# Mean squares of the norms in four column groups, four chunks at a time, in a two-layer diffusion backbone

**Trace summary.** The page is one execution under the profiler, slowest core; times in us unless marked ns, Lnnn a source line. Parts: engine busy times, 40 slices in busy tenths (PEclk is TensorE's granted clock), DMA queues, the critical chain, the costliest instruction groups (busy, mean ns, idle before and its releaser), DMA issues.

```text
span 5613.4 us, 57357 instructions
## 1 busy us (share of the span) xinstructions
PE 4447.6 (79%) x19168; PEld 2455.9 (44%) x19168; DVE 3051.5 (54%) x8176; ACT 1241.3 (22%) x3643; POOL 2763.0 (49%) x2566
## 2 busy tenths in 40 slices
PE   7989798889997887997855558999788889655555
PEld 4467643433585344653411115558533455311111
DVE  0211767776217776556676542431677655777643
ACT  1321222333212321112211112540133211111111
POOL 0000466666304655666677770000366466777776
PEclk9889898888998888998977888999888999877778
DMA  5544799988747878999999992114688799999999
GB/s 189 189 153 142 282 367 340 335 311 331 253 137 279 324 286 304 379 398 358 356 390 369 394 389 83 55 39 154 221 310 318 278 366 399 391 391 391 362 403 353
DMA packets 464130, 1651.73 MB, mean 294 GB/s; under 512 B 51168, under 2 KB 57440, under 8 KB 463840
## 3 DMA queue, kind: packets, MB, share of 16 engines
q0 software_dynamic: 368640, 1342.34, 63.2%
q1 hardware_dynamic: 95200, 305.73, 15.2%
HBM read 1645.77 MB, written 2.10 MB: 294 GB/s over the span
## 4 chain that ended last, share of the span: by engine, by line
PE 50%; POOL 15%; DVE 13%; DMA 11%; issue 7%; ACT 3%; SPq 0%; DVEq 0%; POOLq 0%; ACTq 0%; PEldq 0%
PE banks L647 16%; PE banks L925 10%; DMA vb<-in_peer_v_dram,idx 8%; POOL vb L1446 8%; POOL ub L1435 7%; DVE ub L1386 5%; PE banks L736 4%; PE banks L663 3%; PE banks L773 3%; PE banks L835 3%; PE banks L812 2%; PE banks L758 2%; PE banks L823 1%; DMA ub<-in_peer_u_dram,idx 1%; PE banks L715 1%
## 5 line engine op out<-in xcount | busy, mean ns | idle before, releaser
L1435 POOL DMA_INDIRECT ub<-in_peer_u_dram,idx x1280 | 1424.1, 1113 | 2270.7 <-DVE idx L1374 1375.1
L925 PE MATMUL banks<-vb,dg 128*64 128x512 f32 x5120 | 1571.7, 741 | 695.7 <-DMA vb<-in_peer_v_dram,idx 626.4
L1386 DVE CUSTOM_DVE_ANT_0 ub<-ub,h2cur 128x1024 f32<-128x1024 f32 x1280 | 1529.6, 1223 | 611.1 <-DMA ub<-in_peer_u_dram,idx 485.9
L1446 POOL DMA_INDIRECT vb<-in_peer_v_dram,idx x1280 | 1338.3, 1046 | 561.0 <-issue 342.5
L925 PEld LDWEIGHTS banks<-vb,dg 128*64 128x64 f32 x5120 | 406.7, 160 | 1596.1 <-issue 1336.4
L647 PE MATMUL banks<-region,wring 128*128 128x256 f32 x3840 | 882.2, 390 | 35.8 <-ACT region L989 25.3
L647 PEld LDWEIGHTS banks<-region,wring 128*128 128x128 f32 x3840 | 738.7, 195 | 215.8 <-issue 104.9
L1135 ACT ACTIVATE dg<-consts,wgt 128x64 f32<-128x64 f32 x1280 | 358.4, 337 | 836.5 <-PE banks L925 425.3
L647 PE MATMUL banks<-h2T,wring 128*128 128x256 f32 x1280 | 316.9, 406 | 21.1 <-ACT h2T L989 21.1
L1329 DVE SCALAR_TENSOR_TENSOR region<-region,banks 128x256 f32<-128x256 f32 x120 | 50.5, 421 | 486.0 <-PE banks L647 485.9
L736 PE MATMUL banks<-region,wring 128*128 128x256 f32 (+1 forms) x1056 | 260.7, 404 | 48.0 <-ACT region L989 48.0
(11 more groups left out here) (146 smaller groups left out, 4004.9 us busy)
## 6 DMA issues: line engine op xcount, KB each, us to landing
wring<-w_gate_dram SPq DMA_DIRECT2D x120, 512.0 KB, 5.0
wring<-w_mod_dram SPq DMA_DIRECT2D x96, 512.0 KB, 4.6
wring<-w_pq_dram SPq DMA_DIRECT2D x80, 512.0 KB, 5.4
wring<-w_branch_dram SPq DMA_DIRECT2D x60, 512.0 KB, 3.6
wring<-w_out_dram SPq DMA_DIRECT2D x40, 512.0 KB, 4.7
ub<-in_peer_u_dram,idx POOLq DMA_INDIRECT x1280, 6.6
vb<-in_peer_v_dram,idx POOLq DMA_INDIRECT x1280, 6.6
region<-in_na_rpb_dram SPq DMA_DIRECT2D x64, 256.0 KB, 3.0
```

Source lines behind the costliest of these rows:

```text
L925: ins = nc.tensor.matmul(bank(ACC[a])[64 * g:64 * g + 64, :], dg[:, n % DG_RING, :], vb[:, n % V_RING, a * 512:(a + 1) * 512], start=first ...
L1386: nc.vector.tensor_tensor_reduce(out=ub[:, n % U_RING, :], in0=ub[:, n % U_RING, :], in1=h2cur[:, g, :], scale=1.0, scalar=0.0, op0=ALU.mu ...
L1435: pool.indirect_dma_start(ub[:, n % U_RING, :], None, u_rows, bass.IndirectOffsetOnAxis(ap=idx[:, u % IDX_RING, j:j + 1], axis=0)).then_in ...
L1446: pool.indirect_dma_start(vb[:, n % V_RING, :], None, v_rows, bass.IndirectOffsetOnAxis(ap=idx[:, u % IDX_RING, j:j + 1], axis=0)).then_in ...
```

**Starting point.**

| what | value |
|---|---|
| median of 3 runs | 5595.64 us |
| profiled execution, its time / its span | 5615.22 / 5613.4 us |
| busy share PE, PEld, DVE, ACT, POOL | 79%, 44%, 54%, 22%, 49% |
| mean granted TensorE clock | 0.867 |
| chain that ended last: PE, POOL, DVE, DMA, issue | 50%, 15%, 13%, 11%, 7% |
| of it L773 (spread), L758 (stat) | 3%, 2% |
| PE busy on L758 / on L773 | 127.72 us (420 instructions) / 187.23 us (588) |
| DMA share 3360 to 3500, 3500 to 3640, 3640 to 3780 us | 0.29, 0.20, 0.09 |
| DMA share 1120 to 1260, 1260 to 1400, 1820 to 1960, 4060 to 4200 us | 0.84, 0.89, 0.88, 0.86 |

**Task.**

```python
def rms_norm(x, g):
    y = x * rsqrt(mean(x * x, axis=-1, keepdims=True) + EPS)
    return y * g

# per layer (2 layers), context stream of 256 tokens, latent stream of 512 tokens, all float32:
naq, nak, nav, cq, ckv, kr, uv, gate = split(h @ w_in, IN_SPLITS, axis=-1)
q, k = rms_norm(split_heads(naq, 8), na_g_q), rms_norm(split_heads(nak, 8), na_g_k)    # 64 features a head
q2 = split_heads(rms_norm(cq, mla_g_cq) @ mla_w_uq, 8)                                 # 96 features a head
qn, qr = rms_norm(q2[..., :64], mla_g_qn), rms_norm(q2[..., 64:], mla_g_qr)
kv = rms_norm(ckv, mla_g_ckv)
kn = rms_norm(split_heads(kv @ mla_w_uk, 8), mla_g_kn)
krr = rms_norm(kr, mla_g_kr)
...   # three attention and gating branches, gated merge, residual
...   # PEER layer: top-k of product keys, then rows of peer_u and peer_v gathered by expert
```

**Patch.** The chunks of a batch are dealt over four groups (`it["group"]`, the chunk's number modulo 4; the second chunk of `cq` shares the group of the first, since both add into one row). The `stat` matmuls of four chunks are issued one behind another, each with its output in the 32 columns of its own group, so that the held bank now has up to 128 rows in use. The squares have 8 buffers where they had 3. Root and reciprocal run over all groups in use, and the `spread` matmuls read the 32 rows of their chunk's group, so that successive chunks use different row groups.

```diff
-        sq = at3(E + 2304, 3, N)
+        sq = at3(E, 8, N)
...
         def run_batch(l, s, name, items, cost, between=None):
+            done = 0
             for i, it in enumerate(items):
...
+                if it["key"][2:] == ("cq", 1):
+                    it["group"] = items[i - 1]["group"]
+                else:
+                    it["group"] = i % 4
                 emit(("raw", l, name, i), cost)
-                if i:
-                    emit(("stat", l, name, i - 1))
-            emit(("stat", l, name, len(items) - 1))
+                if i - done == 4:
+                    emit(("stat", l, name, done, i))
+                    done = i
+            emit(("stat", l, name, done, len(items)))
             emit(("root", l, name))
...
                 elif op == "stat":
-                    cnt["sq"] += 1
+                    cnt["sq"] += i1 - i0
                     pe.wait_ge(sq_ready, cnt["sq"])
-                    ins = nc.tensor.matmul(bank(cnt["held"])[0:32, 0:N], sel[q0:q1, off:off + 32],
-                                           sq[q0:q1, i % 3, :], start=(i == 0), stop=(i == len(items) - 1),
-                                           skip_group_check=True)
+                    for i in range(i0, i1):
+                        it, g = items[i], groups[i]
...
+                        ins = nc.tensor.matmul(bank(cnt["held"])[32 * g:32 * g + 32, 0:N], sel[q0:q1, off:off + 32],
+                                               sq[q0:q1, i % 8, :], start=(i == groups.index(g)),
+                                               stop=(g not in groups[i + 1:]), tile_position=(q0, 32 * g), skip_group_check=True)
...
+                    g0 = 32 * it["group"]
                     for p0, p1, row in it["spread"]:
-                        ins = nc.tensor.matmul(bk[p0:p1, 0:N], ident[0:32, row:row + 1].broadcast_to([32, p1 - p0]),
-                                               rs[0:32, :], start=True, stop=True, tile_position=(0, p0))
+                        ins = nc.tensor.matmul(bk[p0:p1, 0:N], ident[g0:g0 + 32, g0 + row:g0 + row + 1].broadcast_to([32, p1 - p0]),
+                                               rs[g0:g0 + 32, :], start=True, stop=True, tile_position=(g0, p0))
...
-                    frees(nc.scalar.activation(rs[0:32, :], bk[0:32, 0:N], ACT.Sqrt, bias=epsc[0:32, 0:1]), key)
+                    rows = 32 * (max(it["group"] for it in batches[(l, name)]) + 1)
+                    frees(nc.scalar.activation(rs[0:rows, :], bk[0:rows, 0:N], ACT.Sqrt, bias=epsc[0:rows, 0:1]), key)
...
-                    link(nc.vector.reciprocal(rs[0:32, :], rs[0:32, :]))
+                    link(nc.vector.reciprocal(rs[0:rows, :], rs[0:rows, :]))
```

More of the change, by code:

```diff
@@ L750, in _ @@
                 elif op == "stat":
-                    _, l, name, i = step
+                    _, l, name, i0, i1 = step
                     items = batches[(l, name)]
-                    it = items[i]
-                    cnt["sq"] += 1
+                    groups = [it["group"] for it in items]
+                    cnt["sq"] += i1 - i0
                     pe.wait_ge(sq_ready, cnt["sq"])
-                    which, q0, q1 = it["pick"][0]
-                    off = which - it["row"]
-                    ins = nc.tensor.matmul(bank(cnt["held"])[0:32, 0:N], sel[q0:q1, off:off + 32],
-                                           sq[q0:q1, i % 3, :], start=(i == 0), stop=(i == len(items) - 1),
-                                           skip_group_check=True)
-                    if i == len(items) - 1:
+                    for i in range(i0, i1):
+                        it, g = items[i], groups[i]
+                        which, q0, q1 = it["pick"][0]
+                        off = which - it["row"]
+                        ins = nc.tensor.matmul(bank(cnt["held"])[32 * g:32 * g + 32, 0:N], sel[q0:q1, off:off + 32],
+                                               sq[q0:q1, i % 8, :], start=(i == groups.index(g)),
+                                               stop=(g not in groups[i + 1:]), tile_position=(q0, 32 * g), skip_group_check=True)
+                    if i1 == len(items):
                         fills(ins, (l, name, "stat"))
@@ L998, in _ @@
                     bk = whole(act, key)
-                    nc.scalar.activation(sq[p0:p1, i % 3, :], bk[p0:p1, 0:N], ACT.Square).then_inc(sq_ready, 1)
+                    nc.scalar.activation(sq[p0:p1, i % 8, :], bk[p0:p1, 0:N], ACT.Square).then_inc(sq_ready, 1)
                     frees(nc.scalar.activation(it["dest"], bk[p0:p1, 0:N], ACT.Copy, scale=gain_of[l][p0:p1, g:g + 1]), key)
```

**Forecast.** TensorE was taken to set the pace in the batches of norms. Mean squares (70 to 80 us) and key spreads (40) gave 115 us gross, 73 net after gathers and dots: from 5596 to 5523 us, between 5478 and 5572.

**Effect.** Run time went down by 1.6%.

The changed kernel takes 5508.11 us, the median of 4 runs (5498.03 to 5530.74), beside 5600.07 us for the kernel before on the same chip (5584.25 to 5610.14). The ratio is 0.9836, with a 95% interval from 0.981 to 0.9863, so it is 77 to 106 us faster, and most likely 92.

A forecast was written before the change was run, and what follows sets the result against it.

The forecast's parts named there:

- TensorE sets the pace of keys, at 1.12 us, until ScalarE does, at about 0.75 us: Batches of norms: keys follow every 1.12 us on TensorE; sped up, they run into ScalarE's 0.75 us and gain 0.35 us.
- Four mean squares take about 0.8 us instead of 2.4: Batches of norms: four mean squares issued behind one another take about 0.8 us, not 2.4, gaining near 0.4 us a chunk.
- The mean squares bring 70 to 80 us: Projection and mean-square part of the norm batches: the gain over 210 chunks is 70 to 80 us.
- The spreads of keys fall from 0.88 us to VectorE's 0.45, a gain of 40 us: Spreads of keys: changing row groups let weights load while a matmul streams, so VectorE bounds keys at 0.45 us; 40 us.
- The gathers take back half of what lies outside 3360 to 3780 us: Outside that DMA-idle stretch, gathers and VectorE's dots take back half of 85 us; inside, about 30 us counts fully.
- a change of row group that drains the array: Spreads: each of 588 instructions takes 0.44 us, 257 us instead of 187; about 5620 us; slower by over 0.3%: chance 0.04.

**Why the prediction was right in its direction and range, and wrong in two steps.**

**The main cause.** The kernel went from 5600.07 to 5508.11 us because TensorE, which set the pace in the batches of norms, got through them sooner. The one profiled execution of each kernel, 117 us apart, shows where: the stretches from the first square of a batch to its root gave 64 us, the spreads 38 us. With the mean squares as changed and the spreads issued group by group, so that successive ones share a row group, the kernel took 5546.86 us, 65 us under before (52 to 79 by the interval of its ratio). With the row groups in turn and the mean squares one at a time it took 5578.23 us, 29 us under (16 to 41). The two make 94 us, and the whole change was measured at 92; with intervals this wide the fit of the two figures is partly chance.

**TensorE sets the pace of keys, at 1.12 us, until ScalarE does, at about 0.75 us.** Right where there are no gathers: a key takes 0.73 us after the change, and what TensorE waits for is the square.

**Four mean squares take about 0.8 us instead of 2.4.** Right, a little too dear: 0.64 us. The Trainium skill, in "TensorE: Matmul & The Clock Gate", Part 3 on packing small matmuls, says that matmuls in different tiles of the array run concurrently; the trace agrees, with eight instructions of 388 ns each in 0.64 us.

**The mean squares bring 70 to 80 us.** Slightly too high: 64 us in the profiled pair. The prediction saw one gain where there are two. With four at a time but all in one column group the kernel took 5575.69 us and its stretches up to the root were 28 us shorter than before; the four column groups took off the other 36. A price for each mean square (0.61 us before, 0.18 forecast, 0.16 measured) holds both, since a change between projection and mean square also costs TensorE time: in one column group, eight instructions one behind another took 1.84 us to the start of the next projection, 0.46 us a mean square, where one between two projections took 0.55 us.

**The spreads of keys fall from 0.88 us to VectorE's 0.45, a gain of 40 us.** The size was right, 38 us in the pair at 0.50 us a key, but the reason failed. The prediction took 0.44 us an instruction as what it costs to stay in one place of the array, with weight loads uncovered, and expected the row group to hide the loads. In fact TensorE stood at its lower clock there: over the spreads of that batch the granted clock was 0.59, and over those of its keys 0.50. The trace of the kernel before has the same instructions, 32 rows in one place, at both clocks: 14 of them took 6.23 us at a granted clock of 0.50 and 3.23 us at 1.00, so 0.44 and 0.23 us each. With the spreads contracting over all 128 rows, in one place of the array, the clock stayed at 1.00 over that batch's spreads and an instruction took 0.23 us. What the row groups do is let several spreads stream at once, so that even at 1.2 GHz the 22 instructions of keys take 5.50 us instead of 9.64 and VectorE is the limit; issued group by group, with the same rows and sizes, they went back to 0.4 us each. VectorE was rightly named as the limit; that the row groups brought the spreads there for another reason than the one given is luck.

The Trainium skill's page "TensorE: Matmul & The Clock Gate", Part 3 on packing small matmuls, states that a weight load overlaps with running matmuls only where their row groups differ, which is what the prediction leaned towards. The traces here do not agree with it: at a granted clock of 1.00, instructions of 256 columns in one place took 0.23 us each, and instructions of 512 columns (seven in 3.17 us at 3455.75 us in the trace of before) 0.45 us each. The time follows the columns, and loads in one place add nothing that can be seen.

**The gathers take back half of what lies outside 3360 to 3780 us, so that 115 us gross become 73 net.** This step failed: far less than half was taken back. In the pair the last batch was over 113 us sooner. Of that, 27 us came in the three batches of that stretch (30 expected) and 86 outside them (85 expected gross, 42 net). That 113 lies so close to 115 is partly luck, since the two terms of the sum gave 102 us in all and 77 outside the three batches; the rest came from stretches that the prediction put at nothing. On the medians, where the whole is 92 us instead of 117, the net gain is still some 20 us above the forecast.

The shares of DMA that the prediction read, 0.84 to 0.9, do not say who sets the pace. In the trace of before, from 1185 to 1212 us, a batch of 16 makes its mean squares with gathers in full flow (the window, its us, then busy us of PE, PEld, DVE, ACT and POOL, the granted clock, the DMA share and GB/s):

```profile
1185.00:1212.00 27.00, 25.48 (x107) 8.51 (x106) 15.57 (x43) 16.10 (x47) 20.99 (x19) 0.99 0.97 357
```

The DMA share is 0.97, and yet TensorE is busy for 25.48 of 27 us, and the stretch from first square to root fell by 5.6 us, from 26.6 to 21.0, where a batch without gathers gained 6.3 (19.2 to 12.9). A busy DMA was thus not one that TensorE waited for in that stretch; that the gathers are issued ahead of their use is the likely reason, but no run tried it.

Something was taken back elsewhere. Two batches of 12 chunks lie among gathers; from first square to root they gained 0.9 us and lost 1.0, where the batch of 12 without gathers gained 3.2. The first of them, before and then after:

```profile
677.60:747.40 69.80, 67.14 (x297) 38.83 (x296) 45.78 (x132) 17.90 (x54) 51.50 (x49) 1.00 1.02 399
```

```profile
663.00:732.00 69.00, 64.25 (x297) 38.49 (x296) 43.09 (x121) 17.96 (x54) 48.27 (x48) 1.00 1.02 401
```

TensorE was busy for 2.9 us less and the stretch was hardly shorter; TensorE then waited 3.4 us for gathered rows (2.6 before) and 1.3 us for ScalarE. The spreads with gathers kept less too: in the long batches the six with gathers gained 2.5 us each on average (15.1 in all), the two without 4.3 (8.5 in all). VectorE has the dots to do there as well; no run separates the two.

**The rival, a change of row group that drains the array (5620 us).** It did not show: 36 spread instructions in changing row groups took 3.65 us, where in one row group they took 4.84.

**What to carry to other kernels.**

Small matmuls that fill 32 columns should be collected and issued together, each in its own column group; here collecting them was worth 28 us and the groups 36 more, while the groups without the collecting gained 3. Before a price per instruction is taken from a trace, read the granted clock of that very stretch, and look for the same instruction at the other clock: 0.44 us was 0.23 us at half clock, and another change, spreads that read all 128 rows in one place, was as good as the one that was built (5496.70 us, intervals overlapping with 5508.11). Whether gathers in the background will swallow a gain is not read from the DMA share, nor from TensorE's busy share alone: with a DMA share near 1, one stretch kept 5.6 us of gain and another 0.9, where TensorE, once it was faster, waited 4.7 us for gathered rows and for ScalarE instead of 2.6.

**What the runs showed of the hardware that was not expected.**

TensorE's clock was lower in spreads that use 32 rows than in the same spreads with 128. In the eight batches of 16, the granted clock over the spreads lay between 0.58 and 0.82 in the five kernels with 32 rows, whatever the order of their row groups, and between 0.85 and 1.00 in the two kernels with 128. In the batch of the second layer that has no gathers it was 0.59 (before), 0.70 and 0.73 (row groups in turn), 0.58 and 0.59 (one row group at a time), and 1.00 in both kernels with 128 rows, where TensorE was busy for 12.8 of 14.0 us. At 0.59 it had been busy for 18.0 of 18.5 us, so the clock was low in a stretch that was hardly idle.

The number of rows is not all that counts. In the 5.3 us of spreads at 3458.8 us of the kernel before, with 32 rows, the clock stayed at 1.00, and in the first batch of the changed kernel with 128 rows it was 0.70: the clock had fallen at 122.9 us, 8 us before its spreads, and came back at 136.6 us in the midst of them. In the kernel before, the clock had also fallen once at 3618.0 us, in a wait of 1.5 us for ScalarE ahead of the spreads; after the change the same wait passed without a fall in that batch and with one in the next. What decides is not shown.

Four matmuls on 32 columns took 0.64 us together in four column groups, and 1.91 us in one.
